# The last expert couples of a mixture-of-experts kernel: a reordered weight stream, a last tile in pieces, a rewritten end

### Which function is being tuned?

```python
def moe_block(h, w_router, b_router, w1, b1, w2, b2):   # h (256, 1024), 32 experts, float32
    logits = (h @ w_router + b_router).astype(jnp.float32)
    top_val, top_idx = lax.top_k(logits, TOP_K)          # TOP_K = 4
    gates = jax.nn.softmax(top_val, axis=-1).astype(h.dtype)
    ...
    def expert_block(args):
        xb, e = args
        hm = xb @ w1[e] + b1[e]                          # w1[e] (1024, 2048)
        glu = jnp.minimum(hm[:, :D_FF], SWIGLU_LIMIT)
        lin = jnp.clip(hm[:, D_FF:], -SWIGLU_LIMIT, SWIGLU_LIMIT)
        act = glu * jax.nn.sigmoid(SWIGLU_ALPHA * glu) * (lin + 1.0)
        return act @ w2[e] + b2[e]                       # w2[e] (1024, 1024)
    ...
    return jnp.einsum('tk,tkd->td', gates, y_sel)

    # end of the layer and of the trunk
    x = x + gate_f[:, None, :] * y.reshape(b_, seq_len, d)
    return rms_norm(x, final_norm_w)
```

### Which lines change?

In the last two couples (PREV = 14, LAST = 15) the second w2 tile of PREV is loaded, and used, after the four w1 tiles of LAST; so these two couples are written out straight instead of running in the loop. The very last tile is loaded in three pieces (half, quarter, quarter), with a semaphore for each. In every couple the last w1 tile finishes its first half of the columns earlier (`half_mm`), and the hidden rows are taken out and turned in that order. The last steps of a couple's second w2 tile finish one half of the result earlier (`y_half`). At the end, the output gate is multiplied into the last couple's result before the scatter, the sum of all earlier couples is gated and added to `x` before the last scatter, the four scattered parts are added straight from PSUM to `x`, ScalarE squares halves, one Sqrt over the reciprocals replaces Ln and Exp for both token halves together, the last product is shared between VectorE and ScalarE, and there are four stores of 256 KB instead of two of 512 KB.

```diff
+        LAST = PAIRS - 1
+        PREV = LAST - 1
+        END = [(PREV, q) for q in range(5)] + [(LAST, q) for q in range(W1_TILES)] + [(PREV, 5), (LAST, 4), (LAST, 5)]
+        LAST_CUTS = (0, 2048, 3072, 4096)
...
+        Y_ORDER = (0, 2, 1, 3)
...
-            with sp.Fori(1, PAIRS) as i:
+            with sp.Fori(1, PREV) as i:
                 pair_tiles(i, i * 2, i * 2 + 1)
+            for p, (g, q) in enumerate(END):
+
+                sp.wait_ge(tile_used, PREV * TILES + (p + 1 - EXPERT_RING // 2))
+                if (g, q) != (LAST, TILES - 1):
+                    for ab in range(2):
+                        expert_tile(2 * g + ab, q, ab, g)
+                    continue
+                for piece in range(3):
+                    cols = slice(LAST_CUTS[piece], LAST_CUTS[piece + 1])
+                    for ab in range(2):
+                        s = slot_of(g, q, ab)
+                        full = expert_full[s] if piece == 0 else last_full[(ab, piece)]
+                        sp.dma_start(expert_slot(s)[:, cols], w2_v[:, 2 * LAST + ab, q - W1_TILES, cols]).then_inc(full, 16)
...
-            for tt in range(TT):
-                sp.wait_ge(fin_ready, tt + 1)
-                sp.dma_start(out[0, tt * P:(tt + 1) * P, :], h[:, tt, :]).then_inc(st_out, 16)
-            sp.wait_ge(st_out, 32)
+            for hf in range(2):
+                cols = slice(512 * hf, 512 * hf + 512)
+                for tt, ready in enumerate((fin_dve, fin_act)):
+                    sp.wait_ge(ready, hf + 1)
+                    sp.dma_start(out[0, tt * P:(tt + 1) * P, cols], h[:, tt, cols]).then_inc(st_out, 16)
+            sp.wait_ge(st_out, 64)
...  ScalarE
-            def y_out():
-
+            def y_out(g, w2_end):
+
+                a.wait_ge(y_half, g + 1)
                 nc.scalar.activation(ysb[:, 0:512], ps[:, 4, :], ACT.Copy).then_inc(ysb_ready, 1)
+                a.wait_ge(tile_used, w2_end)
                 nc.scalar.activation(ysb[:, 512:1024], ps[:, 5, :], ACT.Copy).then_inc(ysb_ready, 1)
...
-            def body(g):
-
-                a.wait_ge(tile_used, g * TILES + W1_TILES)
+            def hidden(g, w1_end, gather_next=True):
+
+                a.wait_ge(half_mm, g + 1)
                 nc.scalar.activation(hs_glu[:, 0:512], ps[:, 0, :], ACT.Copy).then_inc(hs_act, 1)
-                nc.scalar.activation(hs_lin[:, 0:512], ps[:, 2, :], ACT.Copy).then_inc(hs_act, 1)
-                a.wait_ge(gather_mm, g + 2)
-                xs_scale(0)
-                xs_scale(1)
+                a.wait_ge(tile_used, w1_end)
+                nc.scalar.activation(hs_glu[:, 512:1024], ps[:, 1, :], ACT.Copy).then_inc(hs_act, 1)
...
-            for tt in range(TT):
-                a.wait_ge(fin_sq, tt + 1)
-                norm_square(tt)
-            rsqrt_guess(3, TT, TT)
+            nc.scalar.activation(small[:, 67:68], small[:, 26:27], ACT.Sqrt)
+            for k, n in enumerate(Y_ORDER):
+                tt, cols = n // 2, slice(512 * (n % 2), 512 * (n % 2) + 512)
+                a.wait_ge(x3_ready, k + 1)
+                nc.scalar.activation(h[:, tt, cols], x_sb[:, tt, cols], ACT.Square,
+                                     accum_out=small[:, 16 + n:17 + n]).then_inc(x3_sq, 1)
+            a.wait_ge(x3_var, 1)
+            nc.scalar.activation(small[:, 26:28], small[:, 26:28], ACT.Sqrt).then_inc(x3_guess, 1)
+            for hf in range(2):
+                cols = slice(512 * hf, 512 * hf + 512)
+                a.wait_ge(x3_rstd, 1)
+                a.wait_ge(x3_norm, hf + 1)
+                nc.scalar.activation(h[:, 1, cols], yacc[:, 1, cols], ACT.Copy, scale=small[:, 29:30]).then_inc(fin_act, 1)
...  VectorE
-            for n in range(4):
-                add_y(n_more + PAIRS, n)
-
-            v.wait_ge(y_added, n_more * 4 + (4 * PAIRS + 4))
+            v.wait_ge(y_added, n_more * 4 + 4 * PAIRS)
             for tt in range(TT):
                 step(V.tensor_tensor(yacc[:, tt, :], yacc[:, tt, :], gate_f[:, :], ALU.mult))
-                after(fin_sq, tt + 1, V.tensor_tensor(x_sb[:, tt, :], x_sb[:, tt, :], yacc[:, tt, :], ALU.add))
+                step(V.tensor_tensor(x_sb[:, tt, :], x_sb[:, tt, :], yacc[:, tt, :], ALU.add))
+            for hf in range(2):
+                cols = slice(512 * hf, 512 * hf + 512)
+                v.wait_ge(ysb_ready, n_more * 2 + (2 * PAIRS + hf + 1))
+                V.tensor_tensor(ysb[:, cols], ysb[:, cols], gate_f[:, cols], ALU.mult).then_inc(yg_ready, 1)
             v.wait_ge(ld_fin, 16)
-            rstd(3, 4)
-            for tt in range(TT):
-                final_norm(tt)
+            for k, n in enumerate(Y_ORDER):
+                tt, cols = n // 2, slice(512 * (n % 2), 512 * (n % 2) + 512)
+                v.wait_ge(sc_mm, n_more * 4 + (4 * PAIRS + k + 1))
+                after(x3_ready, k + 1, V.tensor_tensor(x_sb[:, tt, cols], x_sb[:, tt, cols], ps[:, Y_BANKS[n], :], ALU.add))
+
+            def norm_part(hf):
+                cols = slice(512 * hf, 512 * hf + 512)
+                V.tensor_tensor(yacc[:, 1, cols], x_sb[:, 1, cols], norm_w[:, cols], ALU.mult).then_inc(x3_norm, 1)
+
+            norm_part(0)
+            val, guess, corr = (small[:, 24 + 2 * m:26 + 2 * m] for m in range(3))
+            v.wait_ge(x3_sq, 4)
+            step(V.tensor_tensor(val, small[:, 16:20:2], small[:, 17:20:2], ALU.add))
+            step(V.tensor_scalar(val, val, 1.0 / D, EPS, ALU.mult, ALU.add))
+            after(x3_var, 1, V.reciprocal(guess, val))
+            norm_part(1)
+            v.wait_ge(x3_guess, 1)
+            step(V.tensor_tensor(corr, guess, guess, ALU.mult))
+            step(V.tensor_tensor(corr, corr, val, ALU.mult))
+            step(V.tensor_scalar(corr, corr, -0.5, 1.5, ALU.mult, ALU.add))
+            after(x3_rstd, 1, V.tensor_tensor(corr, corr, guess, ALU.mult))
+            for hf in range(2):
+                cols = slice(512 * hf, 512 * hf + 512)
+                V.scalar_tensor_tensor(out=h[:, 0, cols], in0=x_sb[:, 0, cols], scalar=small[:, 28:29], in1=norm_w[:, cols],
+                                       op0=ALU.mult, op1=ALU.mult).then_inc(fin_dve, 1)
...  TensorE
+            def last_body():
+
+                pe.wait_ge(st_ready, LAST + 1)
+                for i in range(W1_TILES):
+                    gate_up(LAST, i)
+                hidden(LAST, False)
+                down(PREV, 1)
+                pe.wait_ge(ysb_ready, LAST * 2 + 2)
+                scatter(LAST)
+                pe.wait_ge(act_ready, LAST * 2 + 1)
+                down(LAST, 0)
+                pe.wait_ge(act_ready, LAST * 2 + 2)
+                pe.wait_ge(pickg_ready, LAST * 4 + 6)
+                turn_gates(LAST + 1)
+                down(LAST, 1)
+                pe.wait_ge(y_added, LAST * 4 + 4)
...
             body(0, True)
-            with pe.Fori(1, PAIRS) as i:
+            with pe.Fori(1, PREV) as i:
                 body(i)
+            body(PREV, skewed=True)
+            last_body()
...
-            pe.wait_ge(ysb_ready, n_more * 2 + (2 * PAIRS + 2))
             pe.wait_ge(st_ready, n_more + (PAIRS + 1))
-            for n in range(4):
+            for k, n in enumerate(Y_ORDER):
+                if k % 2 == 0:
+                    pe.wait_ge(yg_ready, k // 2 + 1)
                 into_tokens(n)
```

More of the change, by code:

```diff
@@ L297, in build @@
         st_ready = sem("st_ready")
+        last_full = {(ab, piece): sem(f"last_full{ab}{piece}") for ab in range(2) for piece in (1, 2)}
+        half_mm = sem("half_mm")
         hs_act = sem("hs_act")
@@ L309, in build @@
         y_added = sem("y_added")
-        fin_sq = sem("fin_sq")
-        fin_ready = sem("fin_ready")
+        y_half = sem("y_half")
+        yg_ready = sem("yg_ready")
+        x3_ready = sem("x3_ready")
+        x3_sq = sem("x3_sq")
+        x3_var = sem("x3_var")
+        x3_guess = sem("x3_guess")
+        x3_rstd = sem("x3_rstd")
+        x3_norm = sem("x3_norm")
+        fin_dve = sem("fin_dve")
+        fin_act = sem("fin_act")
         st_out = sem("st_out")
@@ L351, in expert_slot, with stream_at, slot_of @@
             return raw_b[:, s - EXPERT_RING // 2, :]
-        def slot_of(q, ab):
-            return (2 * q + ab) % EXPERT_RING
+        LAST = PAIRS - 1
+        PREV = LAST - 1
+        END = [(PREV, q) for q in range(5)] + [(LAST, q) for q in range(W1_TILES)] + [(PREV, 5), (LAST, 4), (LAST, 5)]
+        LAST_CUTS = (0, 2048, 3072, 4096)
+        def stream_at(g, q):
+            if isinstance(g, int) and g in (PREV, LAST):
+                return PREV, END.index((g, q))
+            return g, q
+        def slot_of(g, q, ab):
+            return (2 * stream_at(g, q)[1] + ab) % EXPERT_RING
         def wait_tile(engine, g, q, ab):
-            engine.wait_ge(expert_full[slot_of(q, ab)], g * 32 + 16 * (1 + q // (EXPERT_RING // 2)))
+            base, p = stream_at(g, q)
+            engine.wait_ge(expert_full[slot_of(g, q, ab)], base * 32 + 16 * (1 + p // (EXPERT_RING // 2)))
```

(127 more changed lines are left out.)

### Where does the old version spend its time?

The page is one execution under the profiler, slowest core; times in us unless marked ns, Lnnn a source line. Parts: engine busy times, 40 slices in busy tenths (PEclk is TensorE's granted clock), DMA queues, the critical chain, the costliest instruction groups (busy, mean ns, idle before and its releaser), DMA issues.

```text
span 1286.0 us, 14474 instructions
## 1 busy us (share of the span) xinstructions
PE 1133.2 (88%) x5707; PEld 582.3 (45%) x5707; DVE 389.3 (30%) x817; ACT 196.5 (15%) x431; POOL 15.8 (1%) x29
## 2 busy tenths in 40 slices
PE   5799899898798979898898989898898989898984
PEld 3677799757442424434343424334242424244341
DVE  6386783325340303122030303031130303031223
ACT  3024421202120202101010102011010102011012
POOL 0200000000000000000000000000000000000000
PEclk9789999999799999999999999999999999999998
DMA  9965625647399999999999999999999999999990
GB/s 366 359 227 196 222 98 168 225 156 309 119 430 430 430 430 432 431 431 432 430 431 431 431 431 431 431 431 430 431 432 432 431 431 430 431 431 431 431 410 34
DMA packets 67603, 466.94 MB, mean 363 GB/s; under 512 B 8148, under 2 KB 33032, under 8 KB 42872
## 3 DMA queue, kind: packets, MB, share of 16 engines
q1 hardware_dynamic: 64928, 460.11, 86.5%
q0 software_dynamic: 1616, 6.23, 1.3%
q10 hardware_dynamic: 1032, 0.23, 0.1%
HBM read 463.93 MB, written 2.62 MB: 363 GB/s over the span
## 4 chain that ended last, share of the span: by engine, by line
PE 66%; DMA 26%; DVE 4%; SPq 2%; ACT 1%; issue 1%; ACTq 0%; DVEq 0%
DMA raw_ring<-in_w_mlp_dram 24%; PE ps L1580 19%; PE ps L1592 17%; PE ps L1345 5%; PE ps L1570 5%; PE ps L1564 4%; PE ps L1334 3%; PE ps L1600 2%; PE ps L1490 2%; PE ps L1479 2%; DMA raw_ring<-in_w_in_dram 1%; PE ps L1431 1%; DVE acc L780 1%; SPq L394 1%; DMA raw_ring<-in_w_ada_dram 1%
## 5 line engine op out<-in xcount | busy, mean ns | idle before, releaser
L1580 PE MATMUL ps<-raw_ring,xs 128*64 128x512 f32 x1280 | 355.4, 612 | 64.7 <-DMA raw_ring<-in_w_mlp_dram 34.2
L1580 PE MATMUL ps<-raw_b,xs 128*64 128x512 f32 x768 | 244.9, 630 | 27.2 <-DMA raw_b<-in_w_mlp_dram 27.2
L1580 PEld LDWEIGHTS ps<-raw_ring,xs 128*64 128x64 f32 x1280 | 116.2, 141 | 291.0 <-issue 289.2
L1592 PE MATMUL ps<-raw_b,act 128*64 128x512 f32 x768 | 226.7, 595 | 0.0
L1190 DVE COPY h<-ps 128x512 f32<-128x512 f32 x16 | 11.1, 692 | 623.2 <-PE ps L1580 623.2
L1580 PEld LDWEIGHTS ps<-raw_b,xs 128*64 128x64 f32 x768 | 79.3, 144 | 103.1 <-issue 103.1
L1592 PE MATMUL ps<-raw_ring,act 128*64 128x512 f32 x256 | 113.3, 595 | 1.0 <-issue 1.0
L1592 PEld LDWEIGHTS ps<-raw_b,act 128*64 128x64 f32 x768 | 69.1, 137 | 66.6 <-issue 66.6
L714 ACT ACTIVATE h<-ps 128x512 f32<-128x512 f32 x16 | 9.6, 598 | 539.6 <-PE ps L1580 539.6
L1345 PE MATMUL ps<-raw_ring,hT 128*128 128x256 f32 x384 | 85.5, 382 | 0.0
L1345 PEld LDWEIGHTS ps<-raw_ring,hT 128*128 128x128 f32 x384 | 73.0, 192 | 10.1 <-issue 0.5
(11 more groups left out here) (278 smaller groups left out, 787.6 us busy)
## 6 DMA issues: line engine op xcount, KB each, us to landing
raw_b<-in_w_mlp_dram SPq DMA_DIRECT2D x96, 2048.0 KB, 17.0
raw_ring<-in_w_mlp_dram SPq DMA_DIRECT2D x96, 2048.0 KB, 16.8
raw_ring<-in_w_ada_dram SPq DMA_DIRECT2D x24, 1024.0 KB, 8.2
raw_ring<-in_w_in_dram SPq DMA_DIRECT2D x20, 1024.0 KB, 7.7
raw_ring<-in_w_out_dram SPq DMA_DIRECT2D x4, 1024.0 KB, 5.3
raw_ring<-in_w_proj_a_dram SPq DMA_DIRECT2D x2, 1024.0 KB, 5.3
raw_ring<-in_w_proj_b_dram SPq DMA_DIRECT2D x2, 1024.0 KB, 7.9
bias_rows<-bias POOLq DMA_DIRECT2D x1, 1536.0 KB, 9.4
```

The source lines that it names most:

```text
L1580: last = mm(ps[64 * ab:64 * ab + 64, nb, :], xs[:, 2 * i + j, SLOTS * ab:SLOTS * ab + SLOTS], expert_slot(slot_of(i, ab))[:, 2 * FF * j + ...
L1592: last = mm(ps[64 * ab:64 * ab + 64, 4 + nb, :], act[:, 4 * i + j, SLOTS * ab:SLOTS * ab + SLOTS], expert_slot(slot_of(W1_TILES + i, ab))[ ...
```

### What were the times without the change?

| | |
|---|---|
| time, median of 3 runs | 1294.69 us (1291.07 to 1295.38) |
| the profiled execution: time / span | 1287.92 us / 1286.0 us |
| PE busy | 1133.2 us (88%) |
| DVE busy | 389.3 us (30%) |
| ACT busy | 196.5 us (15%) |
| DMA, all moved / mean over the span | 466.94 MB / 363 GB/s |
| mean granted TensorE clock (share of full speed) | 0.958 |

### What was expected?

The prediction took the weight stream to bound the couples, so only the end counts: PE finishes 4 us earlier, then 11.8 us follow instead of 21.4, 13.6 us sooner in all. Forecast 1281.1 us, range 1276.5 to 1287.

### Faster or slower?

New time over old: 0.9903, so faster.

The changed kernel took 1279.63 us (median of 4 runs, 1278.65 to 1280.81). The kernel before took 1292.88 us in the runs on the same chip (1290.56 to 1295.38), a ratio of 0.9903 with a 95% interval of 0.9878 to 0.9929. The difference of the medians is 13.3 us; the interval leaves room for 9 to 16 us. The kernel before scatters: over 35 later runs it lay between 1288.07 and 1295.69 us, with medians of 1290.5 and 1289.8 us in two groups, so that part of the 13.3 us is scatter of the few runs of before. The two profiled executions have spans of 1286.0 and 1277.1 us, 8.9 us apart; that of the kernel before (1287.92 us) was faster than every timed run of it, so 8.9 us is a low figure.

A forecast was written before the change was run, and what follows sets the result against it.

The forecast's parts named there:

- the weight stream bounds the couples, and nothing inside them counts: Looped couples: weights stream at 431 GB/s without a gap, PE busy 53 of 59 us, so changes there cost and give nothing.
- the gating of the sum leaves the path: Kernel end: the 5 us of gating the accumulated sum go ahead of the last weight product.
- the table loads: Kernel end, behind the last weight product: both ScalarE table loads of 1.28 us leave the path.
- the reordered couples: Last two couples, from the tile landing at 1234.9 us: PE finishes about 1260.5 instead of 1264.6 us, 4 us earlier.
- half products 1.3, store 3.0: Very end: two half products take 1.3 us and the store after them 3.0 us.
- the scatter: Behind the last weight product: gated copy 0.45 us, then scatter 3.45 us.
- the last tile in pieces: End of the weight stream: PE, not the last pieces, sets the finish, so the cut into three gains nothing.
- The way to the slower side: Last two couples: fetching written-out code stalls beyond PE's 6 us idle per couple, breaking the stream; about 1299 us, chance 0.02 slower.

### Why was the prediction right in its total and wrong in three of its terms?

The total was forecast as 13.6 us less, for 1281.1 us; measured were 1279.63 us and 13.3 us less. That the two agree so well is in part luck. The forecast took its 13.6 us from 1294.69 us, the median of three runs; over the larger groups of runs (medians 1290.5 and 1289.8 us) the kernel before is 4 to 5 us faster than that, and against them the change is worth some 10 to 11 us. The traces show 10.4 us less from the landing of the third weight tile from the end (the prediction calls it the fourth) to the end of the span: 2.7 us in PE's work and 7.7 us behind it, where 4 and 9.6 were forecast.

**The main cause is the rewritten end: what VectorE and ScalarE do behind the last weight product.** With everything else of the change undone and only the end new (and the last tile in pieces), the kernel took 1283.34 us, against 1290.97 us with the end undone as well: 7.6 us, with intervals of the ratios that lie apart. The traces say the same: 13.7 us instead of 21.4 us from the last weight product to the end of the span.

**Right: the weight stream bounds the couples, and nothing inside them counts.** The prediction said that the new order of halves within the couples gives and costs nothing. With only that left (and the last tile in pieces) the kernel took 1290.97 us against 1290.52 us before, ratio 0.9997 (0.9980 to 1.0013). The stream moved 431 GB/s before and after.

**Right: the gating of the sum leaves the path, and is the largest part.** It was 5.05 us behind the last scatter and is now done while PE multiplies the last tiles. Put back behind the scatter, alone, it made the kernel 7.3 us slower (1286.91 us): 5.1 us for itself and the rest for the four additions that could no longer run beside the scatter.

**Right: the table loads.** The prediction took both loads of 1.28 us off the path. The stretch from the squares' end to the first product shrank from 3.85 to 2.0 us, by 1.85 us and not by 2.56, since a reciprocal and a half product now stand in it; the one load that is left runs beside the scatter. No run undid this alone; the 1.85 us is read from the traces. The Trainium skill, "ScalarE: Activation LUTs", section "What ACT_TABLE_LOAD costs", has about 1.283 us for the load itself, and the trace agrees with 1.28 us. It adds about 1.380 us of drain, 2.66 us in all for every switch; here the measurement differs and decides, for in the kernel before the load ran from 1276.51 to 1277.79 and the Ln behind it began at 1277.81 us.

**Right in kind, too large against the kernel before: the reordered couples.** The prediction gave 4 us to the skew (PREV's second w2 tile behind LAST's w1 tiles) and to the gather that the last couple no longer makes. From the landing to the end of the last weight product it summed 25.6 us; the changed kernel took 27.2 us and the kernel before 29.9 us, so 2.7 us were gained. The sum took PE to be free when the tile landed. PE was still at the last w1 product and the turns, and began 1.35 us later: that w1 product ran 8.78 us where the kernel before took 7.09 us. The other 0.2 us is the scatter, 3.70 us where 3.5 was counted. Like for like, with the same slow w1 product in both traces, the way from the landing to the end of the last weight product is 31.6 us with natural order and gather, 30.2 us without the gather and 27.2 us with the skew as well: 1.5 us for the gather left out and 3.0 us for the skew, 4.5 us. In time, undoing the skew alone gave 1283.33 us, 3.7 us more than the changed kernel, but with intervals that overlap; the cost of the gather could be seen in the trace alone (medians of 1283.33 us without it and 1283.34 us with it).

**Wrong: "half products 1.3, store 3.0".** This is the step that failed by most. The prediction took the 3 us between the last product and the end of the kernel before as a fixed tail, and expected that halving the last products between two engines would save the other half. But the first of the two stores was issued after the first product, at 1281.66 us, and its bytes flowed while the second product was formed; from that issue to the end it is 4.35 us, not 3. From the first product to the end the changed kernel took 5.9 us, against 4.3 counted. With the old products and two stores it was 5.65 us in the trace of the kernel before, and 6.0 and 6.1 us in the two runs with the old end put back, so the shared product and the four stores together gained nothing that these traces can show. The half product puts the first issue 0.5 us earlier; the bytes, which fill the DMA engines at about 400 GB/s, then took 3.3 us from the first to the last instead of 2.6. Two stores of 512 KB in place of the four changed neither the time (1279.29 us) nor, by more than 0.3 us, the trace. The shared product was not undone by itself. The Trainium skill, "DMA: Bandwidth & Descriptors", section "Anatomy of one DMA — SWDGE (gpsimd) path", gives each transfer issued from GpSimd a fixed part of about 2 us beside bytes at 436 GB/s; by that rule, an estimate, 1.05 MB would take 2.4 + 2.0 = 4.4 us. These stores are issued from SyncE, so it is a comparison only: from the first issue to the end the trace shows 4.35 us with the two staggered stores of the kernel before and 5.1 us with the four of the changed kernel.

**Wrong by 0.4 us: the scatter.** It was put at 3.9 us behind the last product and took 4.3 us. The halves of the result are copied, then multiplied by the gate, and only then scattered: PE waited 0.65 us for the first half where 0.45 was counted, and the scatter took 3.69 us where 3.45 was counted.

**Not on the path, as said: the last tile in pieces.** After 1226.64 us PE's waits in the changed kernel name no transfer; it runs behind the stream there. The pieces did not bring the last bytes sooner either: they trickle in until 1256.2 us, where the stream of the kernel before stopped at 1253.4 us, 1.4 us of which is the later stream. PE began the last weight product at 1256.30 us without a wait. Undoing the pieces alone was not tried.

**The way to the slower side did not come.** The two couples written out brought no gap into the stream.

Open: whether the last w1 product of the kernel before is usually slow. In its one trace it took 7.09 us; in the traces of the three kernels with natural order it took 8.8 us, and with natural order, gather and old end the way from the landing to the end was 52.9 us, against 51.3 us in the kernel before and 40.9 us in the changed one. So the traces put the gain between 10.4 and 12 us, and the runs with few repeats do not settle it.

### What carries over to other kernels?

Behind a stream that ends at a fixed time, count what stands between the last landing and the last store, and move ahead of it everything that doesn't need the last data: here, gating and adding an accumulated sum early took 5 of the 7.7 us off the end. A last product and its store are one pipeline: count from the issue of the first store (4.35 us to the end here), not from the end of the last product (3 us), for with the last products halved and the stores cut the stretch stayed as long as it was. And before believing a total that fits, add up the pieces on the traces, from a common event such as a landing: here the spans were 1.5 us below that sum and the medians of a few runs 3 us above it.

### What did the runs show of the hardware that was not expected?

In the trace of the changed kernel, and in five of the six of the experiments, the product of the last couple's last w1 tile took 8.8 us; in the kernel before, and in the changed kernel with its old end, it took 7.09 us. The view of busy time by stretch shows why. The third figure from the end of a line is the granted TensorE clock, as a share of full speed. First the changed kernel, then the kernel before:

```profile
1224.00:1228.00 4.00, 1.40 (x8) 0.70 (x8) 0.00 (x0) 0.00 (x0) 0.00 (x0) 0.92 1.03 442
1228.00:1232.00 4.00, 4.00 (x14) 1.44 (x13) 0.00 (x0) 0.00 (x0) 0.00 (x0) 0.66 1.00 426
```

```profile
1216.00:1220.00 4.00, 4.00 (x14) 1.43 (x12) 0.00 (x0) 0.00 (x0) 0.00 (x0) 0.57 1.00 430
1220.00:1224.00 4.00, 4.00 (x20) 1.39 (x16) 0.00 (x0) 0.00 (x0) 0.00 (x0) 1.00 1.00 430
```

The clock falls for a few microseconds from the level of 2.4 GHz to that of 1.2 GHz (a stretch of 4 us mixes the two; in stretches of 1 us the figure is 0.50 from 1228 to 1230 us, and 1.00 again from 1231), after PE had waited 2.60 us for a tile (2.35 us in the kernel before) and had just begun again. The wait alone does not decide it: in the kernel before PE waited longer for the last w1 tile, and the clock stayed up.

```profile
1234.88 7.09 PE L1580 MATMUL ps<-raw_ring,xs 128*64 128x512 f32 x32 [2.69 <-DMA raw_ring<-in_w_mlp_dram]
```

Nor does it come at one place. In the last couple it fell once in the kernel before, on the second of the four w1 tiles, and once in the changed kernel, on the fourth; in the three kernels with natural order it fell on both. What decides it stays open. As long as PE would wait for its next tile anyway a fall costs nothing: in the kernel before PE still waited 0.90 us for the third w1 tile. On the last w1 tile it costs 1.7 us (8.78 against 7.09), and the skew hides a part: PE's next tile would only have landed at 1236.2 us, the product that follows began at 1237.57, so 1.2 us of the 1.7 reached the end (an estimate from these rows). The kernel with its old end put back bears it out: there the w1 product took 7.09 us, and the way from the landing (1240.70 us) to the end of the last weight product (1266.74) was 26.0 us instead of 27.2.
